# State-space stage: one matmul group and one activation change places with their neighbours

### What is the reference?

```python
u = rmsnorm(x, norm_w) @ w_in                      # z, x, B, C of the group, and dt
xbc_act = silu(conv(xbc))                          # four taps along time
dt = softplus(dt_raw + dt_bias); a_cs = cumsum(dt * a) per chunk of 128 tokens
decay = exp(a_cs[l] - a_cs[s]), causal             # within a chunk
y_diag = (C B^T * decay) @ (x * dt)
y_off = (C @ h_prev) * exp(a_cs)                   # exp(a_cs): the decay pairs' Exp
y = (y_diag + y_off + x * d_skip) * silu(z)
yg = yg * rsqrt(mean(yg * yg) + eps)               # per group of 256 channels
out = x + (yg * gnorm) @ w_out
```

### What was edited?

In TensorE's program, the sums of squares of the last group are issued behind the second half of tile 0 of the next projection, not in front of it. In ScalarE's program the Ln and Exp of the last group's deviation stand in front of the Exp of the decay pairs, not behind it. The first turn, which has no group behind it, keeps its order. Every operation stays as it was.

```diff
@@ TensorE, turn
                 nxt(0, 0)
+                nxt(0, 1)
                 if not first:
                     group_sums(i - 1)
-                nxt(0, 1)
                 nxt(1, 0)
 
                 if not first:
@@ ScalarE, turn
                 act.wait_ge(conv_bc_done.sem, conv_bc_done.at(i, 1))
                 nc.scalar.activation(act_[:, 2:4], act_[:, 2:4], ACT.Silu).then_inc(bc_ready.sem, 1)
 
+                if not first:
+                    group_std(i - 1, second)
                 act.wait_ge(ld_pair, i * 32 + 32)
                 nc.scalar.activation(eexp, pairs[:, :, 1, :], ACT.Exp).then_inc(e_ready.sem, 1)
-                if not first:
-                    group_std(i - 1, second)
                 nxt(0)
```

### What does the profiler show before the change?

The page is one execution under the profiler, slowest core; times in us unless marked ns, Lnnn a source line. Parts: engine busy times, 40 slices in busy tenths (PEclk is TensorE's granted clock), DMA queues, the critical chain, the costliest instruction groups (busy, mean ns, idle before and its releaser), DMA issues. The chain is left out here.

```text
span 1585.2 us, 22875 instructions
## 1 busy us (share of the span) xinstructions
PE 1412.5 (89%) x7770; PEld 1096.9 (69%) x7770; DVE 810.0 (51%) x2000; ACT 528.2 (33%) x969; POOL 107.4 (7%) x147
## 2 busy tenths in 40 slices
PE   6989999999998789899998998998878799999396
PEld 3868777877877578588776775866645476677285
DVE  2138667756856500323574476368264466555412
ACT  4233344254333210102233243333244244544102
POOL 0011121212112000010000000000000000000000
PEclk7989999999999899899998998999768899999698
DMA  6076456465645245134205214210331475654211
GB/s 181 4 213 194 130 190 190 144 198 169 190 132 189 68 139 135 30 91 114 67 1 121 67 41 109 79 40 22 93 94 46 126 197 148 182 155 135 66 53 54
DMA packets 145288, 182.25 MB, mean 115 GB/s; under 512 B 46996, under 2 KB 108876, under 8 KB 144860
## 3 DMA queue, kind: packets, MB, share of 16 engines
q1 hardware_dynamic: 133848, 141.31, 30.8%
q0 software_dynamic: 11344, 39.79, 9.0%
HBM read 158.93 MB, written 26.52 MB: 117 GB/s over the span
## 5 line engine op out<-in xcount | busy, mean ns | idle before, releaser
L275 PE MATMUL psum<-arena 128*128 128x260 f32 x1536 | 351.7, 386 | 6.9 <-DMA arena<-in_ssd_w_in 6.9
L275 PEld LDWEIGHTS psum<-arena 128*128 128x128 f32 x1536 | 289.9, 191 | 55.3 <-DMA arena<-in_ssd_w_in 7.3
L328 PE MATMUL psum<-arena 128*128 128x128 f32 (+10 forms) x1372 | 195.1, 286 | 84.4 <-DVE arena L1958 31.6
L1591 PE MATMUL psum<-arena 128*128 128x260 f32 x1120 | 264.1, 391 | 3.2 <-PEq L191 2.5
L328 PEld LDWEIGHTS psum<-arena 128*128 128x128 f32 (+10 forms) x1372 | 152.8, 146 | 140.2 <-issue 46.6
L1591 PEld LDWEIGHTS psum<-arena 128*128 128x128 f32 x1120 | 210.0, 192 | 49.2 <-issue 12.5
L1077 PE MATMUL psum<-arena 128*128 128x260 f32 x656 | 150.4, 394 | 6.7 <-PEq L600 4.8
L1077 PEld LDWEIGHTS psum<-arena 128*128 128x128 f32 x656 | 128.5, 196 | 28.3 <-issue 7.5
L1831 ACT ACTIVATE arena<-arena 128x128 f32<-128x128 f32 (+3 forms) x128 | 71.9, 562 | 163.0 <-DVE arena L1975 157.9
L1217 PE MATMUL psum<-arena 128*128 128x252 f32 x512 | 119.3, 387 | 1.8 <-ACT arena L1212 1.8
L1882 DVE TENSOR_TENSOR arena<-psum,arena 128x260 f32<-128x260 f32 x100 | 42.8, 428 | 148.5 <-PE psum L1591 139.6
(11 more groups left out here) (272 smaller groups left out, 1626.9 us busy)
## 6 DMA issues: line engine op xcount, KB each, us to landing
arena<-in_cache_kv SPq DMA_DIRECT2D x128, 256.0 KB, 4.3
arena<-in_ssd_w_in SPq DMA_DIRECT2D x16, 1024.0 KB, 5.4
arena<-in_nsa_w_in SPq DMA_DIRECT2D x16, 1024.0 KB, 5.2
arena<-scr_rows POOLq DMA_DIRECT2D x16, 520.0 KB, 6.6
arena<-in_ssd_w_in SPq DMA_DIRECT2D x16, 512.0 KB, 5.3
arena<-scr_rows POOLq DMA_DIRECT2D x8, 1024.0 KB
arena<-in_state_ssm POOLq DMA_DIRECT2D x16, 512.0 KB, 5.8
arena<-scr_bc SPq DMA_DIRECT2D x16, 512.0 KB, 4.3
```

Source lines behind the costliest of these rows:

```text
L275: mm = nc.tensor.matmul(psum[:, b + h, 0:HALF], w[:, k, n % 2 * P:(n % 2 + 1) * P], xn[:, k, h * HALF:(h + 1) * HALF], start=(k == 0), sto ...
L328: return nc.tensor.transpose(out, in_, ident[0:k, 0:k])
L1591: mm = nc.tensor.matmul(half_bank(bank), w[:, k, :], x[:, k, :], start=(k == 0 and m in (0, 1, 3, 4)), stop=(k == 3), skip_group_check=m i ...
```

### How fast was the old version?

| | |
|---|---|
| time, median of 3 | 1588.32 us (1585.16 to 1589.49) |
| the profiled execution | time 1586.75 us, span 1585.2 us |
| TensorE matmul busy | 1412.5 us, 89% of the span |
| VectorE busy | 810.0 us, 51% |
| ScalarE busy | 528.2 us, 33% |
| GpSimd busy | 107.4 us, 7% |
| mean granted TensorE clock | 0.934 of full |

### Faster or slower?

Faster: a run takes 1.3% less time than it did.

| | before | after |
|---|---|---|
| time, median | 1588.9 us (1585.16 to 1591.89) | 1569.26 us (1562.95 to 1572.47) |
| ratio | | 0.9867, 95% interval 0.9842 to 0.9892 |
| span of the profiled execution | 1585.2 us | 1569.4 us |
| its TensorE matmul busy | 1412.5 us | 1407.4 us |
| its VectorE busy | 810.0 us | 804.0 us |

The medians differ by 19.6 us; by the ratio the change gains 1.33%, some 21 us (17 to 25). The kernel before had one run more by then than in the table ahead of the prediction. ScalarE's program lost seven table loads (969 instructions before, 962 after).

The account below looks back on a forecast made before the run. TensorE was taken to bound the kernel where the change acts, so what a stop loses the end gains. Five turns at 2.35 us and two at 1.1 us sum to 14 us: 1575 us predicted, range 1570 to 1584.

Parts of the forecast that it names:

- That TensorE stops in two places only, for the Square and for the Ln: TensorE stops before the sums, for the Square, and before the transposes, for the Ln: 18.4 us over seven turns.
- That moving the sums alone would only move the wait, because the Ln is held by ScalarE's order: Removing the stop before the sums alone would move the wait to the transposes, as ScalarE's order holds the Ln.
- That the Ln ends about 2.35 us earlier, by one table load and one Exp: On ScalarE, the pairs' table load of 1.28 us and Exp of 1.07 us leave the front of the Ln.
- That two turns, where VectorE goes round its loop, gain only 1.1 us: In two of seven turns a product the transposes also wait for ends late, so only 1.1 us is gained.
- That both stops go in each of the other five turns, the seventh among them, 2.35 us a turn: In five of seven turns TensorE's stops before the sums and transposes both go, counted as 5 x 2.35 us.
- That a TensorE with fewer gaps may get the lower clock for 30 us more, and the time be 1600 us: Strongest way to the other side: lower clock about 30 us longer, work nearly twice as long, about 1600 us; slower 0.04.
- That the later Exp makes no stop: The pairs' Exp, moved back on ScalarE, is used later by GpSimd and VectorE; no stop was seen from it.

### Why the direction was right and the gain larger than forecast

The forecast was 1575 us, 14 us gained, with 1570 as its lower end; it came to 1569.26 us, some 21 us gained. The main cause of the gain is that ScalarE now makes the last group's Ln before the pairs' Exp. With ScalarE's order alone changed the kernel took 1568.6 us, ratio 0.9881 of the kernel before; with the sums of squares alone moved it took 1590.8 us, ratio 1.0015. The step that failed is that TensorE would gain in two stops only: it also lost time to a collision of VectorE with GpSimd, and to the half clock.

- *That TensorE stops in two places only, for the Square and for the Ln:* this step failed. In two of the seven turns TensorE in the kernel before also waited for VectorE, 1.2 and 2.5 us, since VectorE's scaling of the last group ran while GpSimd multiplied the sample states, and took 3.45 and 4.81 us, not 1.43. The Ln feeds that scaling, so an earlier Ln moved it out of GpSimd's way; in all four profiles of kernels with the early Ln the scaling took 1.43 us in every turn. A kernel in which only GpSimd was made to wait for the scaling took 1580.66 us against 1587.16, ratio 0.9960 (0.9937 to 0.9983): the collision, with the half clock behind it, is worth 6.4 us by itself (3 to 10 by the interval). It was to be seen beforehand: the list of waits had it, with 3.7 us, as had the lengths of the turns, 56.6 and 60.9 us among others of 55.3.
- *That moving the sums alone would only move the wait, because the Ln is held by ScalarE's order:* right. With the sums alone moved, TensorE's wait for the Square fell from 10.2 to 0.5 us, and that for the Ln grew from 8.2 to 21 us. Once the Ln was early, the same move took another 5 us out of the stage (419.8 to 414.8 us, and 420.0 to 415.0 in a second pair of profiles). What either move gains can't be read from its own wait.
- *That the Ln ends about 2.35 us earlier, by one table load and one Exp:* right. In turn 2 it ended 11.1 us behind the start of the Square before, and 8.7 after. Seven loads went from ScalarE's program, and with its order alone changed the Ln no longer held TensorE at all.
- *That two turns, where VectorE goes round its loop, gain only 1.1 us:* right. They gained 0.90 and 1.04 us; the transposes there wait 1.7 us for the product x dt.
- *That both stops go in each of the other five turns, the seventh among them, 2.35 us a turn:* mis-sized in the seventh. Its stops came to 4.3 us before (2.25 and 2.05) and 3.5 after (0.49 and 3.01). Half a tile's time there is shorter, because the output projection has taken the place of the next group's, so TensorE came to the transposes early and waited for the Ln.
- *That a TensorE with fewer gaps may get the lower clock for 30 us more, and the time be 1600 us:* the sign was wrong in the stage. In the kernel before, 16 matmuls behind the 2.5 us wait of turn 6 took 5.19 us and not 3.68, and two transposes 0.2 us more; in turn 7 the sums took 3.61 and not 2.02, the transposes 2.82 and not 1.53, and the products of C and B 1.46 and not 1.06. That is 5.0 us lost to half clock, none of which the kernel after had in those places. Why it kept its clock behind the 3.0 us wait of turn 7 is not shown. The price was high as well: by those sums, 30 us spent at the lower clock lose about 13 us, an estimate, which makes 1588 and not 1600.
- *That the later Exp makes no stop:* right for TensorE. GpSimd's product did wait for that Exp in the seventh turn, and so began only when the first of the two scaling instructions was through. No run moves the Exp without the Ln, so its share is not measured.

The account of the stage closes. TensorE's idle time in it fell by 13.6 us: the two stops gave 10.6 (18.4 down to 7.8, the new wait for x dt counted in) and not 14, the wait for the scaling 3.0. Its busy time fell by 7.1 us (399.5 to 392.4): 5.0 by the clock, and 2.1 at the edges of the stops that went, about 0.3 us in most turns. There, as the rows have it, matmuls that would have overlapped their neighbours run by themselves: 32 matmuls of 0.38 us took 7.18 us in a row, while the first of the sums behind its stop took 0.487 us alone. Together that is the 20.7 us measured in the traces. The forecast had none of the 3.0, the 5.0 and the 2.1; that it missed its range by under 1 us only is partly luck, as the two stops were put 3.4 us too high.

The Trainium skill (SBUF — State Buffer, "Who interferes with whom") says that a VectorE instruction with two SBUF inputs contends with a GpSimd instruction that reads SBUF. Of VectorE's two-port modes the Trainium skill says there that whoever issues first holds the shared ports for its whole instruction while the other fully blocks. The trace of the kernel before shows as much in turn 6: the first of the two scaling instructions, issued ahead of the product, got through, and the second, 0.75 us by itself, took 4.1 us and ended 0.55 us behind the product. The Trainium skill (TensorE: Matmul & The Clock Gate, "What's actually happening") knows two levels of the clock, 1.2 and 2.4 GHz. The trace agrees: its granted clock is 0.50 or 1.00 at any moment, and a window that reads between them, such as 0.58, has both.

### What carries over to other kernels?

Where two engines hold one stop, moving the work of the engine that isn't last only shifts the wait; look for what ends last, and change that first. List every wait of the limiting engine in the stretch, rare ones too, and compare the lengths of turns that should be alike: a turn that is 1 to 6 us longer than its neighbours may hide a collision, and a small shift in time can remove it. Where the room that the shift leaves is small, as the 0.1 us of turn 6, a wait that sets the order is the safer means. Two short stops can be cheaper than one long one of the same sum, since the clock may fall behind the long one, as it did in three turns with the sums alone moved.

### What did the runs show of the hardware?

- With the sums alone moved, the granted clock fell to half behind single waits of 2.6 to 2.7 us in three turns; behind two like them and one of 2.3 us it did not. In the kernel before it stayed at 1.00 behind pairs of waits of 1.0 to 1.5 us in turns 1 to 5, and fell behind the 2.25 and 2.05 us of turn 7; in the kernel after it stayed at 1.00 behind 3.0 us there. The length of the wait alone does not tell.
- An Exp that follows another Exp ran with no table load; Ln and Exp side by side had one each, of 1.28 us.
- The attention behind the stage, the same code in all of these kernels, took 1041.1 us in the profile before (from the first matmul of the output projection to the end of the span), 1044.4 after, and in two profiles of the kernel with ScalarE's order alone changed 1032.5 and 1042.6. Between these two TensorE's busy time there differs by as much, 914 and 925 us, at a mean granted clock of 0.94 and 0.92: the same work, with the clock low for longer. Such a spread of 10 us hides a difference of 5 us in the whole time; the length of the stage, read from its own marks, agreed to 0.2 us between two profiles of one kernel.
